# Spacing out the Q/K loads of an attention unit, and turning both halves of the mixed rows in one place

## What was changed

In attention, the Q/K loads of the next unit are issued one at a time, four in every seven blocks: the 24 loads follow blocks 0, 2, 4, 5, 7, 9, ... up to block 40. Before, twelve loads (the first 512 tokens) went out two after each of blocks 0 to 5, and twelve (the other 1536 tokens, 384 KB each) one after each of blocks 6, 8, 11, 13, ... up to block 33.

In mixing, the four transposes of the attention half of chunk c-1 move from a place of their own ahead of `out_half(0)` to a place behind it, together with the four of the retention half; one semaphore then covers both. The turned K of the chunk goes to slots 4 and 5 of `tp` where it went to slots 0 and 1. The two waits on the dropped semaphore (ScalarE's copy, GpSimd's reuse of `parts`) go to the shared one.

```diff
@@ attention, SyncE @@
+                    n = 0
                     for j in range(NB):
                         store(u, j)
-                        if more:
-                            for n in range(2 * QK_DMAS):
-                                if (n // 2 if n < QK_DMAS else QK_DMAS // 2 + 5 * (n - QK_DMAS) // 2) == j:
-                                    load_qk(sp, D, first, u + 1, 1 - s, n)
+                        if more and j % 7 in (0, 2, 4, 5) and n < 2 * QK_DMAS:
+                            load_qk(sp, D, first, u + 1, 1 - s, n)
+                            n += 1
@@ mixing, TensorE @@
                 for u in range(NU):
-                    last = nc.tensor.transpose(tp[:, u, :], qkv[:, s, 2 + u, :], ident[:])
+                    last = nc.tensor.transpose(tp[:, 4 + u, :], qkv[:, s, 2 + u, :], ident[:])
                 last.then_inc(S["turned"], 1)
...
-            if on(LAG_MIX):
-                pe.wait_ge(S["att_done"], c - LAG_MIX + 1)
-                if not on(0):
-                    pe.wait_ge(S["h_copied"], c - LAG_H)
-                for i in range(4):
-                    last = nc.tensor.transpose(tp[:, 4 + i, :], parts[:, 1 - s, 0, 2 * i:2 * i + 2, :], ident[:])
-                last.then_inc(S["att_turned"], 1)
             if on(LAG_OUT):
...
             if on(LAG_MIX):
                 d = c - LAG_MIX
                 pe.wait_ge(S["ret_done"], d + 1)
+                pe.wait_ge(S["att_done"], d + 1)
                 if on(0):
                     pe.wait_ge(S["k_done"], c + 1)
+                else:
+                    pe.wait_ge(S["h_copied"], c - LAG_H)
                 for i in range(4):
-                    last = nc.tensor.transpose(tp[:, i, :], ret[:, i * P:(i + 1) * P], ident[:])
+                    nc.tensor.transpose(tp[:, i, :], ret[:, i * P:(i + 1) * P], ident[:])
+                for i in range(4):
+                    last = nc.tensor.transpose(tp[:, 4 + i, :], parts[:, 1 - s, 0, 2 * i:2 * i + 2, :], ident[:])
                 last.then_inc(S["mix_turned"], 1)
@@ mixing, VectorE @@
-                nc.vector.tensor_tensor(k_dec[:], tp[:, 0:2, :], k_decay[:], ALU.mult).then_inc(S["k_done"], 1)
+                nc.vector.tensor_tensor(k_dec[:], tp[:, 4:6, :], k_decay[:], ALU.mult).then_inc(S["k_done"], 1)
@@ mixing, ScalarE @@
-                act.wait_ge(S["att_turned"], d + 1)
+                act.wait_ge(S["mix_turned"], d + 1)
@@ mixing, GpSimd @@
-                    pool.wait_ge(S["att_turned"], c - 1)
+                    pool.wait_ge(S["mix_turned"], c - 1)
```

More of the change, by code:

```diff
@@ L971, in mix @@
              "rooted ret_done maxed differed exped dens_done sum_done recip_done weighted parted parts_a att_done "
-             "att_turned mix_turned gated hi_a hi_b lo_a lo_b y0_done y_done y_sq y_mean y_root y_scaled x1_done half_set x_sq x_mean x_root "
+             "mix_turned gated hi_a hi_b lo_a lo_b y0_done y_done y_sq y_mean y_root y_scaled x1_done half_set x_sq x_mean x_root "
              "h2_done h_turned h_copied").split()
```

## What the kernel has to compute

```python
h = rms_norm(x, g_pre_mix[l])
proj = h @ w_in[l]
rq, rk, rv, rg, aq, ak, av = jnp.split(proj, split_idx, axis=-1)
ret = retention_branch(rq, rk, rv, rg, positions)        # reshapes left out
att = dilated_attention_branch(aq, ak, av, positions)
mix = jnp.concatenate([ret, att], axis=-1) @ w_out[l]
x = x + rms_norm(mix, g_post_mix[l])
h = rms_norm(x, g_pre_ffn[l])
f = (jax.nn.silu(h @ w_gate[l]) * (h @ w_up[l])) @ w_down[l]
x = x + rms_norm(f, g_post_ffn[l])
```

## Where the time went without the edit

| | |
|---|---|
| time, median of 3 runs | 2555.95 us (2554.9 to 2557.53) |
| the profiled execution's own time | 2557.53 us |
| its span in the trace | 2555.4 us |
| TensorE matmul busy | 2472.1 us, 97% |
| VectorE, ScalarE, GpSimd busy | 1262.8 us, 876.2 us, 607.2 us |
| TensorE busy in 530 to 780 us (attention) | 245.97 of 250 us |
| TensorE busy in 940 to 1200 us (mixing) | 249.52 of 260 us |
| mean granted clock of TensorE | 0.987 of full speed |

### One profiled run, no edit

How to read it: one execution, slowest core, us unless ns; L and a number is a source line. 1 busy time by engine, 2 the same in 40 slices (tenths; PEclk the granted TensorE clock), 3 DMA queues, 4 the chain that set the end, 5 groups by cost and what they waited for, 6 DMA issues and landing times.

```text
span 2555.4 us, 35371 instructions
## 1 busy us (share of the span) xinstructions
PE 2472.1 (97%) x12312; PEld 2080.1 (81%) x12312; DVE 1262.8 (49%) x2461; ACT 876.2 (34%) x1759; POOL 607.2 (24%) x388
## 2 busy tenths in 40 slices
PE   7999999999999699997999999899999999999998
PEld 6888888889999578786788888778888878888887
DVE  4331456625555467777666566765665532101101
ACT  4301122237777423224444444544444421000000
POOL 0098555533344366661000000000000000000000
PEclk9999999999999799999999999999999999999999
DMA  5413123377774445554432333344333255424343
GB/s 182 146 46 116 63 85 123 121 193 170 186 176 124 152 134 167 181 190 140 140 107 97 125 107 105 126 145 126 107 103 118 91 196 183 158 98 165 107 149 107
DMA packets 259255, 342.03 MB, mean 134 GB/s; under 512 B 18256, under 2 KB 162256, under 8 KB 258896
## 3 DMA queue, kind: packets, MB, share of 16 engines
q1 hardware_dynamic: 259152, 340.67, 42.3%
HBM read 222.76 MB, written 117.83 MB: 133 GB/s over the span
## 4 chain that ended last, share of the span: by engine, by line
PE 55%; DVE 4%; POOL 3%; issue 3%; DMA 1%; ACT 1%; SPq 0%; POOLq 0%; DVEq 0%; ACTq 0%
PE fin_psum_bank L1665 31%; PE fin_psum_bank L1741 17%; PE fin_psum_bank L1219 4%; POOL mx_parts L1388 1%; DVE ff_b_lo L1954 1%; PE fin_psum_bank L1187 1%; POOL mx_q_heads L1366 1%; DMA ff_raw<-in_w_gate 1%; POOL mx_stat L1375 0%; PE fin_psum_bank L1183 0%; PE fin_psum_bank L1195 0%; DVE ff_w_lo L1950 0%; DVE ff_total L2144 0%; PE fin_psum_bank L1206 0%; DVE ff_total L2148 0%
## 5 line engine op out<-in xcount | busy, mean ns | idle before, releaser
L1665 PE MATMUL fin_psum_bank<-ff_b_hi,ff_w_hi 128*128 128x512 f32 x1232 | 483.5, 392 | 19.7 <-ACT ff_taken L1808 7.1
L1665 PE MATMUL fin_psum_bank<-ff_b_lo,ff_w_hi 128*128 128x512 f32 x1232 | 482.5, 392 | 0.0
L1665 PE MATMUL fin_psum_bank<-ff_b_hi,ff_w_lo 128*128 128x512 f32 x1232 | 482.2, 391 | 0.0
L1741 PE MATMUL fin_psum_bank<-ff_down_hi,ff_acts 128*128 128x512 f32 x1408 | 436.2, 390 | 7.3 <-DVE ff_down_lo L2131 4.5
L1946 POOL TENSOR_TENSOR ff_ssq<-ff_ssq,ff_minus_half 128x1 f32<-128x1 f32 x16 | 8.8, 549 | 1340.2 <-DVE ff_ssq L2135 1340.2
L1741 PEld LDWEIGHTS fin_psum_bank<-ff_down_hi,ff_acts 128*128 128x128 f32 x1408 | 265.1, 188 | 64.7 <-issue 4.9
L1665 PEld LDWEIGHTS fin_psum_bank<-ff_b_hi,ff_w_hi 128*128 128x128 f32 x1232 | 233.2, 189 | 71.8 <-ACT ff_taken L1808 8.8
L1741 PE MATMUL fin_psum_bank<-ff_down_lo,ff_acts 128*128 128x512 f32 x704 | 274.6, 390 | 0.0
L1665 PEld LDWEIGHTS fin_psum_bank<-ff_b_hi,ff_w_lo 128*128 128x128 f32 x1232 | 233.2, 189 | 48.8
L1665 PEld LDWEIGHTS fin_psum_bank<-ff_b_lo,ff_w_hi 128*128 128x128 f32 x1232 | 233.2, 189 | 48.1
L1950 DVE TENSOR_TENSOR ff_w_lo<-ff_raw,ff_w_hi 128x512 fp32r<-128x512 f32 x176 | 120.9, 688 | 158.7 <-ACT ff_w_hi L1772 158.7
(11 more groups left out here) (182 smaller groups left out, 4293.7 us busy)
## 6 DMA issues: line engine op xcount, KB each, us to landing
ff_raw<-in_w_gate SPq DMA_DIRECT2D x22, 1024.0 KB, 6.4
ff_raw<-in_w_up SPq DMA_DIRECT2D x22, 1024.0 KB, 5.5
a_hi<-ff_a_hi SPq DMA_DIRECT2D x88, 256.0 KB, 2.1
a_lo<-ff_a_lo SPq DMA_DIRECT2D x88, 256.0 KB, 2.4
ff_acts<-a_hi SPq DMA_DIRECT2D x88, 256.0 KB, 2.8
ff_acts<-a_lo SPq DMA_DIRECT2D x88, 256.0 KB, 3.1
att_out<-at_orow SPq DMA_DIRECT2D x192, 66.0 KB, 2.8
mx_att_in<-att_out SPq DMA_DIRECT2D x16, 792.0 KB, 4.7
```

Source lines behind the costliest of these rows:

```text
L1665: last = nc.tensor.matmul(to, w[:, i, k, :], b[i][:, k, :], start=fresh and k == 0 and which == 0, stop=k == KH - 1 and which == 2, skip_g ...
L1741: last = nc.tensor.matmul(bank[:, ORDER[b], :], acts[n % 4][:, part, c * P:(c + 1) * P], w[k][:, half * GROUP:(half + 1) * GROUP], start=k ...
```

## Expected

TensorE was taken as nearly always busy in both stages, so only its added or removed waits count. From 2556 us, 13 for attention and 6 for mixing gave 2575 us, range 2563 to 2590.

## On the chip

The edit cost 1.0% of the run time.

| | before | after |
|---|---|---|
| time, median of 4 runs | 2555.43 us (2552.84 to 2557.53) | 2581.48 us (2574.7 to 2585.26) |
| ratio, with its 95% interval | | 1.0100 [1.0076, 1.0124] |
| span of the profiled execution | 2555.4 us | 2578.9 us |
| attention, TensorE's first scores to its last values | 555.9 to 850.3: 294.4 us | 555.5 to 867.9: 312.4 us |
| mixing, first transpose to the first feed-forward matmul | 858.3 to 1190.2: 331.9 us | 876.1 to 1213.8: 337.7 us |

The kernel is 1% slower. Of the 23.5 us between the two spans 18.0 came in attention and 5.8 in mixing; the feed-forward did not change, and the projection and the gap between attention and mixing differ by 0.4 us at most.

The account below looks back on a forecast made before the run.

Parts of the forecast that it names:

- The slack: Attention's unit changes: GpSimd's rearrangement has 1.98 us to spare; the last load lands 3.9 us late, so TensorE waits 1.9 us each.
- The queue: Attention's short blocks: late loads probably queue among the stores and land in 7 to 8 us, costing 4 to 5 us per change.
- The path: Attention's unit changes: the late last load delays GpSimd's rearrangement of Q and K, for which TensorE then waits.
- The term of the sum for attention: Attention: TensorE's waits at three unit changes, 12 to 15 us in all, entered in the sum as 13 us.
- Mixing: Output projection's first half: moved transposes no longer hide in the residual wait, about 0.45 us in some 14 steps, 6 us.
- The other suspect: Mixing stage: the later copy to the high part runs beside the gating and costs almost nothing.

## Looking back

### Why the prediction was right, and which term was too small

**The main cause.** The last Q/K loads of a unit are issued too late, and TensorE stands still for them at each of the three changes of unit. Attention took 312.4 us where it took 294.4, which is 18.0 of the 23.5 us in the profile. Two runs show it: with all loads spaced out but the last one sent after block 33 as before, the kernel took 2555.44 us, no different from before (ratio 0.9989 to 1.0010); with nothing but the last load moved to block 40 it took 2566.29 us (ratio 1.0024 to 1.0055). The rest of attention's loss comes from the late loads ahead of the last one, and 5.8 us come from the mixing stage. The attention part was not run by itself; the full change cost 26 us and the mixing part alone 7, which leaves 19 for it.

**The slack, right.** GpSimd's rearrangement was ready 1.98 us before TensorE needed it, and the prediction had the last load land too late for that by 1.9 us at each change even without a queue. With only the last load late TensorE waited 2.18, 2.06 and 2.09 us.

**The queue, right in kind and about in size.** The prediction held that the late loads would queue among the short blocks and land 7 to 8 us after their issue. The last one released its waiters after 7.3, 7.5 and 9.9 us, so the third is over the estimate, against 5.4 to 5.5 us where the last load was late alone. In the 5 us before the issue the DMA share was 1.10 to 1.13 with the full change and 0.45 to 0.47 with the last load late alone. The Trainium skill's page "DMA: Bandwidth & Descriptors", section "Queues, rings and completion order", says that on each DMA engine the descriptors of one queue are consumed in ring order. The traces agree as far as they go: the same load with less in front of it was about 2 to 4.5 us quicker.

**The path, incomplete.** The prediction saw the load reach TensorE only through GpSimd. It also stopped TensorE directly, at the fifth block of the unit, for 2.40, 1.78 and 4.21 us; the second stop, through GpSimd, was then 2.73, 1.15 and 1.28 us. Together they were 5.1, 2.9 and 5.5 us, where 4 to 5 was forecast for each change: 13.5 us, inside the 12 to 15 of the forecast, though no single change lies inside its 4 to 5. Over the stage the waits grew by 12.3 us (8.4 + 5.7 - 1.8), as a wait in the first unit, whose rearrangement starts ahead of the first moved load, was 0.5 us where it was 1.8.

**What was left out: the clock.** The waits explain 12.3 of the 18.0 us. The other 5.7 are TensorE's busy time, which grew from 291.75 to 297.44 us with the same work. The term of the sum for attention, 13 us, was too small because it priced a wait at its own length alone. After three of the six waits TensorE went on at a lower clock for a few us (granted clock 0.62, 0.66 and 0.80 in the mean of 5 us): two blocks from 657.82 to 664.22 took 6.40 us, where two such blocks at the full clock take 3.58, which is 2.8 us more. After the waits that end at 714.03 and 793.62 the next three blocks took 6.16 and 6.09 us, against 4.54 for the same three blocks after 634.11, which ran at the full clock, 1.6 us more each. Together these are 6.0 us, less 1.6 us that the kernel before lost in the same way behind its wait of 1.8 us in the first unit (granted clock 0.74 from 580 to 585 us). That leaves 1.3 us. An estimate for most of it: without a wait a block's scores start about 0.19 us before the last products of the block ahead end, and the six waits more give up that overlap, 1.1 us. With nothing but the last load late the clock cost more than the waits at the three changes: these were 6.3 us, and the two blocks behind each took 7.8 us more than at the full clock.

**Mixing, right.** The four transposes filled the time in which TensorE waits for the scaled residual ahead of the first half of the output projection. Behind that half they fill nothing: the wait grew from 0.17 to 0.61 us, by 0.44 us, a step from 18.60 to 19.03 us, and the stage by 5.8 us; 0.45 us a step and 6 us were forecast. With the mixing part of the change alone, and the loads as before, the kernel took 2562.29 us (ratio 1.0020 to 1.0039). The other suspect, ScalarE's copy that now starts later, was made late with the transposes left in place: 2554.99 us (ratio 0.9988 to 1.0006) and a wait of 0.17 us, so it costs nothing that the runs can resolve, as forecast.

Together 2575 us were forecast and 2581.48 measured. In the trace attention lost 18.0 us where the sum had 13, and mixing 5.8 where it had 6, so 5 of the 6.5 us between the two times are attention's, by the clock. The rest is within the spread of the runs, about 10 us for either kernel. No term of the sum stands for the clock: that the time fell inside the range all the same is owed to the width of the range, and so in part to luck.

### What to carry to other kernels

Before a transfer is moved later, follow everything that it releases and compare the move with the slack at the place where the bottleneck engine asks; here one load of 24 moved by seven blocks used up a slack of 2 us three times and cost 10 us. Independent work ahead of a short, regular wait is worth its full length there, even if the wait left over is only 0.17 us. A wait of 2 to 3 us on a busy TensorE cost nothing beyond itself in one place and about its own length again in clock in most others, so price it as a range.

### What the runs showed of the hardware

- Short waits can cost TensorE its clock, but not each time. In attention, waits of 1.78 and 2.73 us were followed by a mean granted clock of 0.66 and 0.62 over 5 us, and with only the last load late waits of 2.18, 2.06 and 2.09 us by 0.56, 0.66 and 0.50; one of 2.40 us was followed by 1.00 in the next 20 us, and so were those of 1.15 and 1.28 us in the next 5. The same wait of 3.31 us near the end of mixing, ahead of the same 24 products, was followed by 1.00 in the kernel before and by 0.50 in the kernel with only the later copy; the products took 5.6 us in the one and 8.4 in the other. First the kernel before, then the other:

```profile
1180.00:1185.00 5.00, 4.68 (x26) 3.71 (x25) 4.34 (x4) 1.48 (x5) 0.59 (x2) 1.00 0.60 213
```

```profile
1180.00:1185.00 5.00, 4.79 (x11) 3.80 (x12) 4.30 (x6) 1.15 (x2) 0.59 (x2) 0.50 0.41 144
```

The Trainium skill's page "TensorE: Matmul & The Clock Gate", section "What's actually happening", says of the start of a kernel that the number of matmuls at the slow clock varies between runs of the same kernel. The two stretches above show the like in the middle of one, between two kernels that do the same work there.

- With a DMA share of 0.45 to 0.47 in the 5 us before its issue, a 384 KB load released its waiter 5.4 to 5.5 us after the issue; with a share of 1.10 to 1.13 it took 7.3 to 9.9 us.
